# A hybrid decoder layer on 8 cores: first gate blocks, the last head's outputs, token sums, residual blocks and transposes placed elsewhere

## What was changed

- `FIRST`: the first gate column's blocks 11 and 12 are loaded into a buffer of their own by SyncE at row 13 of the last head, blocks 22 and 21 by GpSimd behind the last weight load of attention.
- The last head's outputs for the first 1024 tokens are copied by ScalarE straight into `OT`; the other heads' loads are split over three semaphores and issued in another order, those of the second half earlier.
- The three token sums of the first half are made at the mixer's start, not between attention rows.
- Residual blocks are computed at the places of `BLOCKS` (column, 0 for early in it or 1 for late), not in every odd column; each block's load waits for its own rows' stores.
- The first half's transposes `u2T<-u2s` are issued by ScalarE in the second half's output product; the FFN's first token sum waits for four of them, the second for the other four.

```diff
+        FIRST = [at(f"wsf{b}", 86.125 + 4 * b, [128, 8, 128], F32) for b in range(2)]
...
             for k in range(NH):
-                if tc == 0 and c == 0 and (j, k) in ((0, 0), (1, 0), (1, 1)):
-                    e.wait_ge(s_ot[int(k == 1)], 16 * (9, 7)[k] * (hf + 1))
+                if tc == 0 and c == 0 and (j, k) in ((0, 0), (0, 7), (1, 1)):
+                    g = ((0, 0), (0, 7), (1, 1)).index((j, k))
+                    e.wait_ge(s_ot[g], 16 * ((7, 5, 3) if hf == 0 else (14, 10, 7))[g])
                 ins = e.matmul(out=bt, lhsT=w[:, k, :], rhs=OT[j * NH + k][:, tc * 512:(tc + 1) * 512],
...
+                if hx == HX - 1 and key[2] < 2:
+                    e.activation(out=OT[hx][:, key[2] * 512:(key[2] + 1) * 512], in_=bt, func=AF.Copy).then_inc(s_ev, 1)
+                    return
...
                     e.wait_ge(s_lg, last_llo0 - NSB + 1)
                 if gi == 5:
-                    e.wait_ge(s_ex, NP_ROWS)
+                    e.wait_ge(s_ex, NP_ROWS - 8)
...
+        def gate_block(e, hf, c, x):
+
+            a, b = MIX_SLOT[x]
+            if col_n(hf, c) == 0:
+                e.wait_ge(*((s_wa[1], 16 * 27) if a else (s_cbf, 16 * 3)))
+                return half[1][b] if a else FIRST[b]
+            e.wait_ge(s_half[a][b], 16 * col_n(hf, c))
+            return half[a][b]
+
         def scalar_mix_cast(e, hf, c, t):
...
-            e.activation(out=flat(comb[tile_at["s", hf, c, t] % 12]), in_=flat(half[a][0]), func=AF.Copy).then_inc(s_ca, 1)
+            e.activation(out=flat(comb[tile_at["s", hf, c, t] % 12]), in_=flat(src), func=AF.Copy).then_inc(s_ca, 1)
+
+        BLOCKS = ((2, 0), (4, 0), (6, 0), (7, 1), (9, 1), (11, 1), (13, 1), (15, 0))
+
+        def blocks_at(hf, c):
+
+            if hf == 0:
+                return None, None, None
+            at_ = {b: tb for tb, b in enumerate(BLOCKS)}
+            return at_.get((c, 0)), at_.get((c, 1)), at_.get((c - 1, 1))
 
         def scalar_period(e, hf, c):
+            early, late, after = blocks_at(hf, c)
             if c > mix_cols(hf)[0]:
                 scalar_sig(e, hf, c - 1, 1, 1)
                 e.wait_ge(s_mv, mv_n(hf, c - 1, SEED))
             e.wait_ge(s_gt, prod_n(hf, c, M5))
             e.activation(out=m5[:, :], in_=banks[2], func=AF.Copy).then_inc(s_ma, 1)
-            if hf and c % 2:
-                scalar_hsum(e, 0, c // 2)
             if c + 1 < KC:
                 scalar_mix_cast(e, hf, c + 1, M4)
             scalar_sig(e, hf, c, 0, 1)
+            if early is not None:
+                scalar_hsum(e, 0, early)
...
                 scalar_mix_cast(e, hf, c + 1, M3)
-            if hf and c % 2:
-                scalar_hroot(e, 0, c // 2)
             e.wait_ge(s_gt, prod_n(hf, c, M1))
             e.activation(out=banks[1], in_=banks[0], func=AF.Copy).then_inc(s_ma, 1)
+            if early is not None:
+                scalar_hroot(e, 0, early)
             e.wait_ge(s_gt, prod_n(hf, c, M2))
             sig_free(e, hf, c, 1)
             e.activation(out=sig_tile(hf, c, 1, 1)[:, :], in_=banks[3], func=AF.Copy).then_inc(s_ma, 1)
             scalar_sig(e, hf, c, 1, 0)
+            if late is not None:
+                scalar_hsum(e, 0, late)
             scalar_sig(e, hf, c, 0, 0)
+            if late is not None:
+                scalar_hroot(e, 0, late)
 
         def scalar_mix(e, hf):
...
             for n in range(nchunks):
+                if s == 1:
+                    for tb in ((0, 1, 2), (3, 4), (5, 6), (7,))[n]:
+                        turn_u2T(e, 0, tb)
...
         def vector_period(e, hf, c):
             br = hf == 0 or c > 0
-            res = hf == 1 and c % 2 == 1
-            if res:
-                vector_h(e, 0, c // 2)
+            early, late, after = blocks_at(hf, c)
             if c > (3 if hf == 0 else 1):
...
             e.tensor_tensor(out=banks[0], in0=banks[3], in1=m5[:, :], op=ALU.subtract).then_inc(s_mv, 1)
+            if after is not None:
+                vector_u2(e, 0, after)
+            if early is not None:
+                vector_h(e, 0, early)
             if br:
                 vector_branch(e, hf, c - 1, 0, 0)
...
+                vector_h(e, 0, late)
             t = sig_tile(hf, c, 1, 1)
             e.wait_ge(s_ma, ma_n(hf, c, C21))
             e.wait_ge(s_gt, prod_n(hf, c, M3))
...
-                vector_u2(e, 0, c // 2)
+            if early is not None:
+                vector_u2(e, 0, early)
             e.wait_ge(s_gt, prod_n(hf, c, M6))
             e.wait_ge(s_mv, mv_n(hf, c, SUBT))
             e.tensor_tensor(out=t[:, :], in0=banks[1], in1=t[:, :], op=ALU.add).then_inc(s_mv, 1)
 
         def vector_mix(e, hf):
             if hf == 0:
+                for n in range(3):
+                    vector_mix_sum(e, 0, n)
                 vector_mix_comb(e, 0, 3, M5)
                 for tc in range(2):
...
             for n in range(first, end):
                 if n == 0:
-                    for tb in range(TB):
+                    for tb in range(TB // 2):
                         e.wait_ge(s_t2[tb], 16 * (hf + 1))
                     e.wait_ge(s_mg, 64)
                     if hf:
                         e.wait_ge(s_pd, NQ)
+                elif n == 1:
+                    for tb in range(TB // 2, TB):
+                        e.wait_ge(s_t2[tb], 16 * (hf + 1))
                 elif n == 4 and hf:
                     stored(e, 2)
...
             hx, c = key[0], key[2]
             n = plan.ev_count_o[hx, c]
+            if hx == HX - 1 and c < 2:
+                return
             copied(e, key)
             e.dma_start(out=OTs[hx, :, c * 512:(c + 1) * 512], in_=Ost[n % 2][:, :]).then_inc(s_os[n % 2], 16)
...
-            e.dma_start(out=OT[h][:, :], in_=OTs[h, :, hf * TH:(hf + 1) * TH]).then_inc(s_ot[int(h > 8)], 16)
...
+                    elif w_index(u) == NA - 4:
+                        e.wait_ge(s_cast, cast_count(NA - 2))
+                        for b, x in enumerate((22, 21)):
+                            e.dma_start(out=flat(half[1][b]), in_=gate_src(3, x)).then_inc(s_wa[1], 16)
 
...
         def pool_mix(e, hf):
             if hf == 0:
-                e.wait_ge(s_pv, plan.npv)
                 e.wait_ge(s_ex, NP_ROWS)
-                for h in range(9, HX):
+                for h in (7, 8, 12, 13, 14):
+                    pool_ot(e, h, 0)
+                e.wait_ge(s_pv, plan.pv_count[HX - 1, 1])
+                for h in (9, 10, 11):
                     pool_ot(e, h, 0)
                 for c in range(KC):
...
             e.wait_ge(s_cast, cast_count(NA + 14))
             e.dma_start(out=g2[0][:, :], in_=grow[2]).then_inc(s_g2[0], 16)
+            pool_hload(e, 0, 0)
             for c in range(KC):
+                early, late, after = blocks_at(1, c)
                 if c >= 2:
                     pool_merge(e, 1, c - 2, 1)
-                if c % 2:
-                    pool_hstore(e, 0, c // 2)
-                else:
-                    pool_hload(e, 0, c // 2)
+                if after is not None:
+                    pool_u2store(e, 0, after)
+                    pool_hload(e, 0, after + 1)
+                if early is not None:
+                    pool_hstore(e, 0, early)
+                if late is not None:
+                    pool_hstore(e, 0, late)
                 if c:
                     pool_merge(e, 1, c - 1, 0)
-                if c % 2:
-                    pool_u2store(e, 0, c // 2)
+                if early is not None:
+                    pool_u2store(e, 0, early)
+                    if early + 1 < TB:
+                        pool_hload(e, 0, early + 1)
...
             rows = slice(k * 128, (k + 1) * 128)
+            if hf == 0:
+                e.wait_ge(s_st[tb], st_count(0, tb, 32))
             if tb == 0:
-                stored(e, hf)
+                if hf:
+                    stored(e, hf)
...
+                    if s == 0 and 4 <= k < 20:
+                        pool_ot(e, k - 4, 1)
 
         def pool_gateup(e, hf):
             if hf == 0:
...
                     for q in plan.late_rows(g):
                         sync_turn(e, *q)
+                    if hx == HX - 1 and last and i == 13:
+                        e.wait_ge(s_pj, plan.pj_count[HX - 1, "v", 3])
+                        e.wait_ge(s_w0[2], 16 + 16 * KC)
+                        for b in range(2):
+                            e.dma_start(out=flat(FIRST[b]), in_=gate_src(3, 11 + b)).then_inc(s_cbf, 16)
             for q in plan.late_rows(NP):
                 sync_turn(e, *q)
...
             if hf == 0:
-                for x in (22, 21, 11, 12):
-                    sync_mix_block(e, 0, 3, x)
+                for x in (11, 12):
+                    sync_mix_block(e, 0, 4, x)
                 for c in range(2):
                     e.wait_ge(s_cast, cast_count(NA - 2 + c))
                     e.dma_start(out=wbs[c].rearrange("p j q -> p (j q)"), in_=flat(ring[2 + c])).then_inc(s_w0[0], 16)
```

(53 more changed lines are left out.)

## The computation

```python
# SEQ = D_MODEL = 2048, heads of 128: 8 stick-breaking (sb), 8 forgetting (fox), D_FF = 5632
def token_mixer(u, ...):
    proj = u @ w_in                # q, k, v of both branches, forget logits, g_sb, g_fx
    ...                            # o_sb: stick-breaking attention, o_fx: softmax with forget bias
    merged = jax.nn.sigmoid(g_sb) * (o_sb @ w_branch_sb) + jax.nn.sigmoid(g_fx) * (o_fx @ w_branch_fox)
    return merged @ w_out

def swiglu(u, w_gate, w_up, w_down):
    return (jax.nn.silu(u @ w_gate) * (u @ w_up)) @ w_down

mix = token_mixer(rms_norm(h, norm_mix_pre), ...)
h = h + rms_norm(mix, norm_mix_post)
ff = swiglu(rms_norm(h, norm_ffn_pre), w_gate, w_up, w_down)
h = h + rms_norm(ff, norm_ffn_post)
```

## The kernel as it stood

| | before |
|---|---|
| timed runs, median (3) | 3630.27 us |
| profiled execution, its own time | 3631.47 us |
| its span (slowest core, core 0) | 3629.8 us |
| spans of the 8 cores | 3604.4 to 3629.8 us |
| TensorE matmul busy | 3489.1 us, 96% |
| VectorE / ScalarE / GpSimd busy | 2378.0 / 1545.8 / 330.3 us |
| mean DMA rate | 204 GB/s |

### Its profile

One profiled execution on the slowest core, in us unless ns is written; L12 is line 12 of the kernel. 1 busy time (PEld: TensorE's weight loads), 2 busy tenths in 40 slices (PEclk: granted clock), 3 DMA queues, 4 the chain that ended last, 5 costly groups with the idle time before them and its releaser, 6 DMA issues.

```text
span 3629.8 us, 61064 instructions; the slowest of 8 cores (3604.4 to 3629.8 us)
## 1 busy us (share of the span) xinstructions
PE 3489.1 (96%) x20188; PEld 1743.2 (48%) x20188; DVE 2378.0 (66%) x2412; ACT 1545.8 (43%) x2384; POOL 330.3 (9%) x465
## 2 busy tenths in 40 slices
PE   6999999999988999899998999999999999999999
PEld 6555565665633444344443444444444444444444
DVE  5788889787866664566537888873234777775233
ACT  5566767787862321344324444430002333341001
POOL 1000000000011112122210000000000000000001
PEclk9999999999999999999999999999999999999999
DMA  8566655777866659766696777657664777656568
GB/s 261 129 161 152 145 132 138 168 154 153 172 173 201 196 178 300 239 238 232 235 261 197 255 252 258 225 170 232 211 195 151 236 240 237 211 179 227 178 221 278
DMA packets 466176, 741.72 MB, mean 204 GB/s; under 512 B 337984, under 2 KB 338368, under 8 KB 428368
## 3 DMA queue, kind: packets, MB, share of 16 engines
q1 hardware_dynamic: 424112, 519.62, 50.8%
q0 software_dynamic: 40608, 214.00, 17.5%
q10 hardware_dynamic: 1152, 4.19, 0.3%
HBM read 563.58 MB, written 94.44 MB: 181 GB/s over the span
## 4 chain that ended last, share of the span: by engine, by line
PE 74%; DVE 11%; DMA 10%; issue 4%; ACT 1%; SPq 1%; DVEq 0%; POOL 0%; ACTq 0%; POOLq 0%
PE ps L995 20%; PE ps L929 20%; PE ps L884 9%; PE ps L813 7%; PE ps L855 6%; DVE Pr L1440 5%; DMA wsh<-wfu_t 3%; PE ps L808 3%; PE ps L777 2%; DMA WT<-W 2%; PE ps L1005 2%; PE ps L755 2%; DVE comb L1677 2%; DMA wsh<-wfg_t 1%; DVE W L1445 1%
## 5 line engine op out<-in xcount | busy, mean ns | idle before, releaser
L995 PE MATMUL ps<-u2T,comb 128*128 128x512 bf16 x2816 | 626.3, 381 | 11.6 <-ACT junk L1231 11.6
L1677 DVE TENSOR_TENSOR comb<-wsh,wsh 128x1024 bf16<-128x1024 f32 x440 | 520.8, 1218 | 87.8 <-DMA wsh<-wfg_t 41.0
L929 PE MATMUL ps<-wbf,aT 128*128 128x512 bf16 x2464 | 532.1, 379 | 0.0
L813 PE MATMUL ps<-uT,wbf 128*128 128x512 bf16 x2112 | 497.9, 381 | 4.0 <-ACT sg L1086 4.0
L995 PE MATMUL ps<-ysum,comb 128*128 128x512 bf16 x2112 | 475.3, 380 | 17.6 <-DVE ps L1693 17.0
L1359 DVE CAST wbf<-wst 128x2048 bf16<-128x2048 f32 x162 | 197.9, 1225 | 385.3 <-PE ps L929 282.1
L995 PEld LDWEIGHTS ps<-u2T,comb 128*128 128x128 bf16 x2816 | 276.5, 98 | 347.3 <-issue 17.8
L929 PEld LDWEIGHTS ps<-wbf,aT 128*128 128x128 bf16 x2464 | 241.1, 98 | 290.7
L1231 ACT ACTIVATE junk<-ps 128x512 bf16<-128x512 f32 x120 | 71.6, 597 | 661.9 <-DVE ost L1638 658.0
L1440 DVE TENSOR_TENSOR_SCAN Pr<-kp 128x2047 bf16<-128x2047 f32 (+15 forms) x128 | 310.0, 2422 | 45.4 <-ACT kp L1114 36.9
L995 PEld LDWEIGHTS ps<-ysum,comb 128*128 128x128 bf16 x2112 | 205.9, 98 | 272.2 <-issue 28.5
(11 more groups left out here) (150 smaller groups left out, 3856.0 us busy)
## 6 DMA issues: line engine op xcount, KB each, us to landing
wsh<-wfg_t SPq DMA_DIRECT2D x176, 512.0 KB, 7.5
wsh<-wfu_t SPq DMA_DIRECT2D x176, 512.0 KB, 7.4
wst<-wfd_t SPq DMA_DIRECT2D x88, 1024.0 KB, 6.4
wsh<-wg_t SPq DMA_DIRECT2D x116, 512.0 KB, 7.5
wst<-wqkv_t POOLq DMA_DIRECT2D x42, 1024.0 KB, 6.7
wst<-wo_t SPq DMA_DIRECT2D x32, 1024.0 KB, 11.9
xs<-x SPq DMA_DIRECT2D x16, 1024.0 KB, 11.6
mixs<-ost POOLq DMA_DIRECT2D x64, 256.0 KB, 11.7
```

Of the source, the lines that this page charges most:

```text
L813: ins = e.matmul(out=bt, lhsT=w[:, k, :], rhs=uTs(k, tc * 512, (tc + 1) * 512), start=(k == 0), stop=(k == KC - 1))
L929: ins = e.matmul(out=banks[tb], lhsT=lhs, rhs=w[:, k * 512:(k + 1) * 512], start=(g == 0 and k == 0), stop=(g == ng - 1 and k == 3))
L995: ins = e.matmul(out=banks[bank], lhsT=w[:, k, :], rhs=YS[t][:, k, :], start=(t in (M5, M4) and k == 0), stop=(k == 7), skip_group_check=True)
L1677: e.tensor_tensor(out=flat(comb_tile(hf, q)), in0=flat(a), in1=flat(b), op=op).then_inc(s_cd, 1)
```

## On the chip

The kernel now needs 0.77% more time.

The change makes the kernel slower: 3656.61 us (median of 6 runs, 3646.46 to 3675.0) against 3632.47 us of the kernel before in the same comparison, a ratio of 1.0077 with the 95% interval [1.0045, 1.0109]. The forecast was 3595 us. In some executions, whatever the kernel, one die ran at a lower granted clock and took up to 4314 us; every ratio here leaves them out, while the medians of the runs further down contain them.

What follows compares the result with a forecast made beforehand. The prediction took the kernel to be bound by TensorE, busy 96% of the span, so only its gaps could be won. Its terms, 19 + 11 + 8 - 3 = 35 us, gave 3595 us, range 3583 to 3612.

Steps and rivals of the forecast that it cites:

- 19 us for the second half's mixer: Second half's mixer: TensorE's 16.7 us wait for the seed subtraction goes entirely, plus 2.6 us of slow matmuls; worth 19 us.
- 8 us for the end of attention: End of attention: waits of 5.2 us for last heads' outputs and 2.8 us for a late product go; 8 us.
- 3 us for VectorE's waits for the residual blocks' loads: Residual blocks (7,1) and (15,0): load chains about a column long make VectorE wait; 3 us reach TensorE, taken off.
- 11 us for the start of the FFN: Start of the FFN: 10 us of the 11.6 us wait and 1 us of slow matmuls are won.
- strongest way to a loss: Early gate blocks delay attention's transposes, residual loads hold TensorE some 5 us each, sums wait: 3640 us; chance of slower 0.05.

## Looking back

### Why the prediction was wrong

The main cause of the measured outcome: the eight transposes of the first half went onto ScalarE's DMA queue, a second hardware queue beside SyncE's, while SyncE's 1 MB weight loads of the second half's output product were under way. Side by side, a transpose's packet took some 110 ns on the slowest core (some 35 ns before, on SyncE's queue together with the loads), the DMA engines moved 140 GB/s between 1800 and 1900 us where they had moved 282, and the loads were late too. ScalarE stayed in the issuing of three transposes for 87.52 us. Behind them in its program stood its squares of the output product's banks, which must be over before TensorE may overwrite a bank, and TensorE waited 77.2 us for them in that output product (36 to 59 us on the other cores). Shown by: with the transposes back on SyncE and the rest of the change kept, the kernel takes 0.9935 [0.9916, 0.9953] of the kernel before; with the transposes alone moved, 1.0173 [1.0143, 1.0202]; with them on ScalarE but SyncE's loads held until they have landed, 0.9937 [0.9911, 0.9964].

Point by point, as the prediction put it:

- It gave 19 us for the second half's mixer: the 16.7 us wait of TensorE for VectorE's seed subtraction, which stood behind the first residual block, should go, and the slow matmuls behind it. The mechanism was right, the size was not. The wait went, but from the first gate product to the last branch product core 0 took 12.5 us less (1109.3 to 1801.0 us before, 1098.4 to 1777.6 us after), as small waits of 8.0 us stand where 1.3 us stood, half of them for squares in the first half's output product.
- It gave 8 us for the end of attention, where the last head's first half now stays in SBUF and the first gate blocks come earlier: right. The first gate product starts 10 us earlier, by the median of the cores (1106 to 1096 us).
- It took off 3 us for VectorE's waits for the residual blocks' loads: VectorE waited once, 2.6 us, and none of TensorE's waits in the mixer is for it.
- It gave 11 us for the start of the FFN, as the transposes on ScalarE's queue "no longer stand behind weight loads": the step that failed. They did leave the line, but ran beside the loads instead, and lost more than the line had cost: the stage between mixer and FFN became 34 to 77 us longer. The sum had no term for how long ScalarE would be held while it issued them, or for the squares behind them (77.2 us of waiting on core 0), and none for what transposes and loads on two queues do to each other. That the rest of the change is sound shows in the kernel with the transposes back on SyncE, at 3600.12 us.
- Its strongest way to a loss named late residual loads, late last transposes of attention and sums that still wait, and put the time at 3640 us. The size came out not far off, by luck: none of these mechanisms caused the loss.

What was expected of the transposes at the FFN's start did come once they were kept apart from the loads: in the kernel with the loads held, TensorE waited at most 1.2 us on any core for squares at the FFN's start, where it had waited 11.6 us before on core 0. With the transposes back on SyncE that wait stayed (15.2 us on the slowest core, where VectorE stood 20.91 us for the transposed blocks). The two good placements come out alike, 0.9935 and 0.9937: the second pays for its FFN start with 13.2 us of held weights.

That ScalarE was held and that the two queues got in each other's way are not rivals of equal rank. With ScalarE's squares of the second half left out, and one small copy by VectorE in place of each, the kernel still took 1.0065 [1.0041, 1.0089], because VectorE then waited up to 28.53 us for a weight tile, and TensorE for VectorE. As far as this run goes (ScalarE then issued its eight transposes in one row, so they lay beside the loads for longer), the hold decides through whom the contention reaches TensorE, not whether it does.

The Trainium skill, "DMA: Bandwidth & Descriptors", section "Rules for kernel authors", says that spreading DMAs over SyncE, ScalarE and GpSimd brings no bandwidth, as all run on the same 16 DMA engines and interleave, and that it only saves issue time. The traces agree with the first half and go beyond it: 140 GB/s for 282. On the second, the issue time was not saved here but grew, from 9 to 11 us for one transpose to 87.52 us for three.

The same page of the Trainium skill, section "Queues, rings and completion order", says that each DMA engine takes turns between the queues it has work for, a whole packet at a time. Turns between small transposing packets and large ones of loads could set the transposes back, but this was not tried by itself, and it would not say why the sum of bytes fell too: from 1840 to 1850 us of the changed kernel, 503 transposing packets, 27 of a load and 39 of stores kept the DMA engines at a share above 1, at 45 GB/s. That stays open: no run separates the DMA engines' turns from the making of the descriptors.

### What to carry to other kernels

An engine's DMA queue is not a free lane: before a transfer moves to a second hardware queue, look at what the first one carries in the same microseconds, and keep transposes and bulk loads in one line or apart in time. An engine that issues such a transfer can be held while the DMA engines are behind (87.52 us here), so nothing that a bottleneck waits for should stand behind it. And where a change has several parts, time it with one part put back: here one part hid a gain of 0.65% behind a loss twice as large.

### What the runs showed of the hardware that was not expected

- The time to issue the same group of three transposes from ScalarE was 87.52 us beside weight loads (53 to 83 us on the other cores) and 9.94 us without them.
- Not every stretch with transposes and loads side by side was slow. Two transposes issued at 1875 us of the changed kernel took 5.57 us to issue, and from 1879 to 1882 us 2210 transposing packets took some 18 ns each (81.8% of 16 engines) beside 14 packets of a load. From 1840 to 1850 us 503 took some 360 ns each (114.0%) beside 27 packets of a load and 39 of GpSimd's stores. What sets in the slow stretch stays open.
- Over the whole stage, one transposing packet took some 28 ns with the loads held, at most 35 ns on one queue with them, and 110 ns on the other queue beside them (60 to 90 ns on the other cores). A packet's time may hold waiting, as the DMA share of the stage, summed over the queues, is 1.12. Of these, 28 and 35 ns cannot be told apart, as the estimates are from rounded shares.
- Of TensorE's clock: TensorE stood still from 1805.65 to 1870.08 us of the changed kernel, and from 1810 to 1870 us its granted clock was 0.50, the level of 1.2 GHz; it worked again from 1870.08 us, and from 1874 to 1900 us the clock was 1.00, that of 2.4 GHz. Between 1800 and 1900 us the mean was 0.68, against 1.00 in the kernel before, where TensorE was busy throughout.
